# A transformer layer on one core: query units inside the first conditioning stage, with four smaller moves

## What was changed

INIT becomes eight rounds of four A units and one unit that holds the rows of two tiles for seven of the eight query blocks. `early_unit` multiplies it as soon as its two tiles are modulated, and adds up the seven blocks in seven banks over the eight rounds; the conditioning keeps bank 6. Each round also loads its own two tiles of x, where all of x was one load on ScalarE's queue. The bias tables are multiplied between the A units of round 0. QS is left with the gate columns, now a whole unit, one query unit and four A units. The stages KVS, RNN, CMB and NEXT take their A units in pairs after two G units. The split of MRG's second unit is issued at the end of RNN, and the residual x is loaded in four pieces in CMB. Sixteen small loads become a few packed ones. The diff, cut to its core:

```diff
-INIT = Stage("AAAAAAAA", 4, 0, 0, 0)
-QS = Stage("GGAGGAGGAGGA", 1, INIT.r_end, 1, INIT.a_end)
-KVS = Stage("GAGAGAGA", 3, QS.r_end, QS.g_end, QS.a_end)
-RNN = Stage("GAGAGAGA", 4, KVS.r_end, KVS.g_end, KVS.a_end)
+INIT = Stage("AAAAG" * 7 + "GAAAA", 1, 0, 0, 0)
+EARLY = 7
+QS = Stage("GAAGAA", 1, INIT.r_end, INIT.g_end, INIT.a_end)
+KVS = Stage("GGAAGGAA", 3, QS.r_end, QS.g_end, QS.a_end)
+RNN = Stage("GGAAGGAA", 4, KVS.r_end, KVS.g_end, KVS.a_end)
...
-CMB = Stage("GAGAGAGA", 4, MRG.r_end, MRG.g_end, RNN.a_end)
+CMB = Stage("GGAAGGAA", 4, MRG.r_end, MRG.g_end, RNN.a_end)
...
-NEXT = Stage("GAGAGAGA", 3, FIRST.r_end, FIRST.g_end, FIRST.a_end)
+NEXT = Stage("GGAAGGAA", 3, FIRST.r_end, FIRST.g_end, FIRST.a_end)
...
-                load(INIT, 0, pos, first=pos < RAW_SLOTS)
-            with sp.Fori(1, INIT.n) as i:
-                for pos in range(INIT.U):
-                    load(INIT, i, pos)
+                if pos in INIT.A:
+                    load(INIT, 0, pos, first=pos < RAW_SLOTS)
+                else:
+                    q = pos // 5
+                    sp.dma_start(xt[:, 2 * q:2 * q + 2, :], a["x"][:, 2 * q:2 * q + 2, :]).then_inc(x_in[q % 2], 16)
+                    s, k = INIT.raw(0, pos)
+                    sp.wait_ge(raw_used[s], k)
+                    sp.dma_start(raw[:, s, 0:EARLY * 2 * P], a["w_units"][pos][:, 0:EARLY * 2 * P]).then_inc(raw_in[s], 16)
             for st_ in (QS, KVS, RNN, MRG, CMB, OUT, FIRST, NEXT, FIN[0], FOUT[0], FIN[1], FOUT[1]):
+                if st_.n == 1:
+                    for pos in range(st_.U):
+                        load(st_, 0, pos)
+                    continue
...
-            for n, (dst, v) in enumerate(((condp, 0.0), (f32(whi[0][:]), 0.0), (f32(wlo[0][:]), 0.0), (selt, 0.0), (rel1[32:33, :], 1.0),
+            for n, (dst, v) in enumerate(((condp, 0.0), (selt, 0.0), (rel1[32:33, :], 1.0),
                            (w2b, 0.0), (wcur, 0.0), (ones, 1.0 / D), (epst, EPS), (gs, 0.0))):
                 one(pool.memset(dst if isinstance(dst, bass.AP) else dst[:], v), pool_set, n + 1)
             pool.wait_ge(bias_ok, 1)
+            pool.dma_start(relrow.rearrange("(h y) -> h y", h=H), rrow[:]).then_inc(relrow_out, 16)
+            pool.wait_ge(relrow_out, 16)
...
-            pool.dma_start(z[:], a["x"]).then_inc(z_in, 16)
-            with pool.Fori(1, DC // 2) as i:
+            for i in range(1, DC // 2):
                 for n in range(2):
                     pool.wait_ge(m_add, i * 2 + (n - 1))
                     pool.dma_start(mgl[:, n], src[i * 2 + n]).then_inc(mgl_in[n], 16)
+                if i < 5:
+                    four = slice(4 * i - 4, 4 * i)
+                    pool.dma_start(z[:, four, :], a["x"][:, four, :]).then_inc(z_in[i - 1], 16)
...
                     for q in range(4):
-                        ins = pe.matmul(bank[6 + u // 4 % 2][32 * q:32 * q + 32, :], condp[:, 4 * q + u % 4, :],
+                        ins = pe.matmul(bank[6][32 * q:32 * q + 32, :], condp[:, 4 * q + u % 4, :],
                                         raw[:, s, q * 512:(q + 1) * 512], start=u % 4 == 0, stop=u % 4 == 3)
                     ins.then_inc(raw_used[s], 1)
 
             def a_turn(q):
 
                 pe.wait_ge(ada_cp, q + 1)
-                after(pe, ada_out, q)
                 for e in range(4):
-                    ins = pe.matmul(bank[4][:, 16 * e:16 * e + NSEQ], adp[:, e, :], selq[:], start=True, stop=True)
+                    ins = pe.matmul(bank[6][:, 16 * e:16 * e + NSEQ], adp[:, e, :], selq[:], start=True, stop=True)
                 ins.then_inc(ada_t, 1)
...
-                if kc == 0 and group > 1:
-                    pe.wait_ge(ada_cp, 8 + group - 1)
+                if kc == 0:
+                    pe.wait_ge(ada_cp, 8 + group - 1) if group > 1 else pe.wait_ge(ada_out, 8)
...
+
+            def a_parts(st_, i, u):
+
+                if u % 2:
+                    a_part(st_, i, u - 1)
+                    a_part(st_, i, u)
...
+            pe.wait_ge(t_in, 32)
+            pe.wait_ge(pool_set, 3)
+            pe.matmul(bank[5][0:H, 0:RV], rel1[:], ohr[:, 4:4 + RV], start=True, stop=True)
             pe.wait_ge(cond_ok, 1)
 
-            def init(i):
-                for m in range(2):
-                    a_units(INIT, i, range(4 * m, 4 * m + 4))
-                    if isinstance(i, int) and m == 0:
-                        pe.wait_ge(a_in, 32)
-                    a_turn(quad(i, m))
-
-            steps(pe, INIT.n, init)
...
-            pe.wait_ge(pool_set, N_POOL)
-            pe.wait_ge(dve_set, 1)
-            pe.matmul(bank[5][0:H, 0:RV], rel1[:], ohr[:, 4:4 + RV], start=True, stop=True)
-            for s in range(DEC_S):
-                pe.matmul(bank[2][:, 0:PAST + DEC_S], selt[:, s, :], ohr[:, 3 - s:3 - s + PAST + DEC_S],
-                          start=s == 0, stop=s == 3)
...
-            pe.wait_ge(glo_done, 1)
-            three((whi[0], wlo[0]), DC, [(0, 0, *X, 0, True, True)], lambda kk: kk % 2 == 0 and pe.wait_ge(mod_lo, kk // 2 + 1)).then_inc(unit_done, 1)
-
-            def plain(st_, i, j, ready=None):
+
+            def early_unit(q):
+
+                pe.wait_ge(mod_lo, q + 1)
+                s, k = INIT.rawG(0, q)
+                pe.wait_ge(raw_used[s], k + 1)
+                wt = (whi[q % 2], wlo[q % 2])
+                for u in range(EARLY):
+                    for c in range(2):
+                        n = (c * EARLY + u) * P
+                        ins = step(bank[EARLY_BANK[u]][:, 0:T], wt, slice(n, n + P), X, 2 * q + c, q + c == 0, q + c == 8)
+                ins.then_inc(unit_done, 1)
+
+            def table(u):
+
+                if u == 2:
+                    for s in range(DEC_S):
+                        ins = pe.matmul(bank[3][:, 0:NCMP], selt[:, s, :],
+                                        ohr[:, 34 - s:34 - s + STRIDE * NCMP:STRIDE], start=s == 0, stop=s == 3)
+                    ins.then_inc(bias_mm, 1)
+                    return
+                for s in (2 * u, 2 * u + 1):
...
+            for q in range(8):
+                if q:
+                    pe.wait_ge(ada_out, q)
+                    a_units(INIT, 0, range(4 * q, 4 * q + 4))
+                else:
+                    for u in range(4):
+                        a_units(INIT, 0, (u,))
+                        if u == 0:
+                            pe.wait_ge(dve_set, 1)
+                        if u < 3:
+                            table(u)
+                    pe.wait_ge(a_in, 16)
+                a_turn(q)
+                if q == 1:
+                    pe.wait_ge(bias_ok, 1)
+                if q:
+                    early_unit(q - 1)
+            early_unit(7)
+
+            def plain(st_, i, j, ready=None, m=P):
 
                 b = (st_.g0 + j) % 2
                 after(pe, acc_free[b], i * (len(st_.G) // 2) + (st_.g0 + j) // 2)
-                g_unit(st_, i, j, DC, [(b, 0, *X, 0, True, True)], ready)
-
-            for j in range(8):
-                plain(QS, 0, j)
-                if j % 2:
-                    a_part(QS, 0, j // 2)
+                g_unit(st_, i, j, DC, [(b, 0, *X, 0, True, True)], ready, m)
+
+            for j in range(2):
+                plain(QS, 0, j, m=6 * NP_ if j == 0 else P)
+                for u in (2 * j, 2 * j + 1):
+                    a_part(QS, 0, u)
             for i in range(KVS.n):
                 for j in range(4):
                     plain(KVS, i, j)
-                    a_part(KVS, i, j)
-
-
-            read_out(pe, 0, 0, 2, 0)
+                    a_parts(KVS, i, j)
+
+
...
-            act.dma_start(bada[:], a["b_ada"]).then_inc(a_in, 16)
-            act.dma_start(selq[:], a["selq"]).then_inc(a_in, 16)
+            act.dma_start(rel1[0:32, :], a["rel"]).then_inc(t_in, 16)
+            act.dma_start(ohr[:], a["ohr"]).then_inc(t_in, 16)
+            act.dma_start(keep[:], a["keep"]).then_inc(a_in, 16)
...
-            act.dma_start(xt[:], a["x"]).then_inc(x_in, 16)
-            small = ((lnp, "lnp"), (ident, "ident"), (ohr, "ohr"),
-                     (rel1[0:32, :], "rel"), (maskC, "mask_c"), (graw, "w_gate"), (qb, "b_q"), (kvb, "b_kv"), (gb, "b_gate"),
-                     (rb, "b_r"), (convw, "conv_w"), (lrup, "lru_p"), (cst, "conv_state"), (h0t, "rnn_h"),
-                     (btanh, "b_merge"), (ptab, "page_table"))
-            assert len(small) == N_SMALL
-            for dst, name in small:
-                act.dma_start(dst if isinstance(dst, bass.AP) else dst[:], a[name]).then_inc(b_in, 16)
+            for dst, name in ((early[:], "early"), (late[:], "late"), (gb[:], "b_gate"), (ptab[:], "page_table")):
+                act.dma_start(dst, a[name]).then_inc(b_in, 16)
...
+            for q in range(8):
+                if q == 7:
+                    split_hi(act, INIT, 0, q, EARLY * 2 * P)
+                a_copy(INIT, 0, q)
+                if q < 7:
+                    split_hi(act, INIT, 0, q, EARLY * 2 * P)
```

(170 more changed lines are left out.)

102 lines of the change are left out of this document (28 added, 74 removed).

## What the kernel has to compute

```python
def trunk_layer(x, c, attend, conv_buf, h0, lp):
    ada = jax.nn.silu(c) @ lp['w_ada'] + lp['b_ada']
    sh1, sc1, g1, sh2, sc2, g2 = [a[:, None, :] for a in jnp.split(ada, 6, axis=-1)]
    mix, states = mixer(x * (1 + sc1) + sh1, attend, conv_buf, h0, lp)
    x = layer_norm(ALPHA * x + (1 + g1) * mix, lp['ln_g'][0], lp['ln_b'][0])
    gt, up = jnp.split((x * (1 + sc2) + sh2) @ lp['w_ffn_in'], 2, axis=-1)
    f = (jax.nn.silu(gt) * up) @ lp['w_ffn_out']
    x = layer_norm(ALPHA * x + (1 + g2) * f, lp['ln_g'][1], lp['ln_b'][1])
    return x, states
...
def mixer(h, attend, conv_buf, h0, lp):
    proj = h @ lp['w_in'] + lp['b_in']
    q, kvc, kvs, kvw, nsa_g, r_x, r_y, merge_g = jnp.split(proj, cuts, axis=-1)
    ...
    o_attn = attend(q, kvc, kvs, kvw, gates) @ lp['w_attn_o']
    o_rnn = (hs * jax.nn.gelu(r_y)) @ lp['w_rnn_o']
    g_attn, g_rnn = jnp.split(jax.nn.sigmoid(merge_g), 2, axis=-1)
    out = (g_attn * o_attn + g_rnn * o_rnn) @ lp['w_out']
```

## The kernel as it stood

| | before |
|---|---|
| median of three runs | 1820.86 us (1820.76 to 1821.88) |
| profiled execution, its own time | 1826.85 us |
| its span | 1825.2 us |
| mean granted clock of TensorE | 0.975 |
| busy: PE / DVE / ACT / POOL | 97% / 48% / 37% / 9% |
| DMA over the span | 383.30 MB, mean 210 GB/s |

### Its profile

One profiled execution on the slowest core, in us unless ns is written; L12 is line 12 of the kernel. 1 busy time (PEld: TensorE's weight loads), 2 busy tenths in 40 slices (PEclk: granted clock), 3 DMA queues, 4 the chain that ended last, 5 costly groups with the idle time before them and its releaser, 6 DMA issues.

```text
span 1825.2 us, 33437 instructions
## 1 busy us (share of the span) xinstructions
PE 1766.4 (97%) x13578; PEld 1624.0 (89%) x13578; DVE 878.8 (48%) x1364; ACT 682.9 (37%) x820; POOL 163.5 (9%) x271
## 2 busy tenths in 40 slices
PE   4799999999999999999999999999999999999997
PEld 1279888888999998889988899999999999999997
DVE  1233335655555564555683334444444444444465
ACT  1122225655454453333355333333333333333334
POOL 1014002103323220000000000000000000000001
PEclk9679999999999999999989999999999999999998
DMA  9968776757545456785464764444445444443442
GB/s 360 396 229 299 277 277 243 289 200 273 174 169 196 165 172 256 301 316 209 162 252 156 276 238 161 161 147 152 165 162 203 162 161 161 161 172 131 163 163 90
DMA packets 63599, 383.30 MB, mean 210 GB/s; under 512 B 10605, under 2 KB 10989, under 8 KB 26510
## 3 DMA queue, kind: packets, MB, share of 16 engines
q1 hardware_dynamic: 51408, 346.39, 51.0%
q0 software_dynamic: 9776, 32.32, 5.3%
q10 hardware_dynamic: 2318, 3.19, 0.5%
HBM read 372.83 MB, written 9.03 MB: 209 GB/s over the span
## 4 chain that ended last, share of the span: by engine, by line
PE 89%; DMA 4%; DVE 3%; ACT 2%; ACTq 1%; issue 1%; SPq 0%; DVEq 0%
PE bank L674 27%; PE bank L676 26%; PE bank L675 25%; DMA raw<-in_w_units 4%; PE bank L717 3%; ACTq L1094 1%; PE bank L806 1%; PE bank L693 1%; PE bank L919 1%; PE bank L842 1%; PE bank L929 1%; DVE wxlo L392 0%; DVE wlo L392 0%; DVE wlo L363 0%; ACT whi L356 0%
## 5 line engine op out<-in xcount | busy, mean ns | idle before, releaser
L674 PE MATMUL bank<-xhi,wlo 128*128 128x288 f32 x2688 | 806.5, 300 | 5.6 <-DVE wlo L363 5.5
L675 PE MATMUL bank<-xlo,whi 128*128 128x288 f32 x2688 | 795.7, 296 | 0.0
L676 PE MATMUL bank<-xhi,whi 128*128 128x288 f32 x2688 | 793.0, 295 | 0.0
L363 DVE TENSOR_TENSOR wlo<-raw,whi 128x2048 fp32r<-128x2048 f32 (+1 forms) x231 | 486.7, 2107 | 447.6 <-ACT whi L356 445.6
L356 ACT CAST whi<-raw 128x2048 fp32r<-128x2048 f32 (+1 forms) x231 | 405.5, 1756 | 412.1 <-PE bank L676 314.9
L674 PEld LDWEIGHTS bank<-xhi,wlo 128*128 128x128 f32 x2688 | 506.5, 188 | 36.7 <-issue 35.7
L676 PEld LDWEIGHTS bank<-xhi,whi 128*128 128x128 f32 x2688 | 508.9, 189 | 0.0
L675 PEld LDWEIGHTS bank<-xlo,whi 128*128 128x128 f32 x2688 | 507.6, 189 | 0.6
L676 PE MATMUL bank<-hhi,whi 128*128 128x288 f32 x704 | 208.7, 296 | 0.0
L674 PE MATMUL bank<-hhi,wlo 128*128 128x288 f32 x704 | 208.4, 296 | 0.2 <-DVE wlo L363 0.2
L675 PE MATMUL bank<-hlo,whi 128*128 128x288 f32 x704 | 205.3, 292 | 0.0
(11 more groups left out here) (323 smaller groups left out, 1604.2 us busy)
## 6 DMA issues: line engine op xcount, KB each, us to landing
raw<-in_w_units SPq DMA_DIRECT2D x284, 1024.0 KB, 4.9
raw<-in_w_ffn_out_units SPq DMA_DIRECT2D x64, 704.0 KB, 4.0
mgate<-mg POOLq DMA_DIRECT2D x32, 144.0 KB, 2.4
mgl<-mgate POOLq DMA_DIRECT2D x16, 288.0 KB, 7.4
bz<-relrow POOLq DMA_DIRECT2D x16, 192.0 KB, 3.2
xt<-in_x ACTq DMA_DIRECT2D x1, 2304.0 KB, 12.8
z<-in_x POOLq DMA_DIRECT2D x1, 2304.0 KB, 10.8
out_y<-z SPq DMA_DIRECT2D x8, 288.0 KB, 2.1
```

The source lines that it names most:

```text
L363: nc.vector.tensor_tensor(wlo[e][:, 0:size], raw[:, s, 0:size], f32(whi[e][:, 0:size]), ALU.subtract).then_inc(raw_used[s], 1)
L674: pe.matmul(acc, wt[1][:, w], x[0][:, c, :], start=start, stop=False)
L675: pe.matmul(acc, wt[0][:, w], x[1][:, c, :], start=False, stop=False)
L676: return pe.matmul(acc, wt[0][:, w], x[0][:, c, :], start=False, stop=stop)
```

## Expected

The prediction took DMA to bound the kernel until 100.9 us (busy 0.97 of the time between 28.6 and 100.9 us, at 386 GB/s). Its terms, 20 + 5 + 5 + 2 = 32 us saved, gave 1788 us, range 1774 to 1806 us.

## On the chip

The kernel needs nearly the same time, 0.49% less.

| | before | after |
|---|---|---|
| median | 1820.76 us (1819.58 to 1821.88, 5 runs) | 1812.01 us (1806.98 to 1813.47, 5 runs) |
| ratio after / before | | 0.9951 (0.994 to 0.9963) |
| profiled execution, its span | 1826.85 us, 1825.2 us | 1812.15 us, 1810.3 us |
| mean granted clock | 0.975 | 0.980 |
| DMA | 383.30 MB | 383.98 MB |

The change made the kernel 8.75 us faster (0.5%) where 32 us were forecast. The two spans differ by 14.9 us, more than the medians: the profiled execution of before was 6.1 us above the median of its kernel, that of after at it. So the traces are read for where time sits, the medians for how much it is.

A forecast was written before the change was run, and what follows sets the result against it.

The forecast's parts named there:

- an earlier start of the key/value stage: Start of the key/value stage: seven query units carried into the first conditioning move it from 174.4 to 154 us, saving 20 us.
- conditioning units in pairs: Conditioning units beside two others: 28 pairs save up to 0.19 us each, 5 us in all.
- a split issued earlier: Gap at 415 to 430 us: the split moved up takes 3.2 us idle and 0.15 of the clock, some 5 us.
- the residual loaded in four pieces: Loads at 722 to 730 us: pieces ease them, 2.1 us idle, saving about 2 us.
- 14.0 us were forecast for each: Eight rounds of first conditioning: each loads 5.4 MB at 386 GB/s, 14.0 us, so loads end near 117 us.
- its way to a slower kernel: Gaps in each round keep the clock low: rounds 22 us, key/value stage at 220 us, about 1850 us; chance of slower 0.05.
- 5 of them for slots and clock: Between the end of the conditioning loads and the key/value stage: perhaps 5 us for the four slots and the clock.
- that work at under 12 us a round: TensorE in each round: about 4 us conditioning, 5.6 us query matmuls, some 2 us turning; it fits beside the loads.

## Review

### Why the prediction missed

The direction was right, and the size was not: 32 us forecast, 8.75 us measured. The forecast was a sum of 20 us from an earlier start of the key/value stage and of 5, 5 and 2 us from three small moves (conditioning units in pairs, a split issued earlier, the residual loaded in four pieces). Two steps of it failed, and they are the main causes of the miss. The three small moves alone measured no change clear of the noise (1.9 us by the medians), which is 10 to 12 of the missing 23.25 us. And the key/value stage started 12.2 us earlier and not 20 us, because one round of the first conditioning took 20.9 us where 14.0 us were forecast for each; that is 7.8 us. The rest, some 3.5 to 5.5 us, stays open. The gain that there is comes, by difference, from the query units carried into the first conditioning.

**The last of the eight rounds.** The forecast took all rounds of the first conditioning at 14.0 us each, and so put the start of the key/value stage at 154 us, 20 us earlier. Six rounds took 14.1 us from copy to copy; the last took 20.9 us, and the stage started at 162.2 us, 12.2 us earlier. The diff orders the last round with its query unit first. That unit's slot is given up only when the unit is split, the split (it began at 113.95 us) waits for a weight buffer that the early unit of two rounds before still reads, and only then is the last conditioning unit loaded into the slot; TensorE was busy 13.67 of 21.40 us. With the last round ordered like the others alone, it took 14.0 us, the stage started at 152.4 us, close to the forecast, and the kernel took 1804.55 us in place of 1812.01 us. By their intervals, 0.9919 (0.9893 to 0.9944) and 0.9951 (0.994 to 0.9963) of before, the two medians only just touch. The traces show the round itself: in three more kernels that kept the odd order it took 20.7 to 21.6 us. Even without it the kernel stayed 16.6 us above the forecast.

**The clock behind that round.** Behind the last round the last turn and two early units ran at a mean granted clock of 0.76, a mixture of the two levels (1.2 and 2.4 GHz), and took 15.9 us; with that round ordered like the others they ran at 1.00, the upper level, in 12.4 us. The lower clock came behind the round in which TensorE stood idle 7.7 of 21.4 us, the upper one behind the round with 1.4 of 14.6 us idle. The Trainium skill (TensorE: Matmul & The Clock Gate, Part 1: The HAM clock gate) says that the low clock is the state of an idle array and that activity releases it; the traces agree in direction. The forecast had named low clocks only as its way to a slower kernel. Low clocks are little of the miss: from the landing of the last conditioning weights (123.7 us) to the start of the key/value stage 38.5 us were measured, where the forecast had 37 us, 5 of them for slots and clock.

**Bytes as the reason for 14.0 us.** The number held for six rounds; its reason was not shown, so that it held is in part luck. With one seventh of the query bytes, the rest left out, the rounds took 13.5 us; had bytes alone set them, 0.79 of 5.4 MB less would have made 14.1 us into about 12.0 us. The chain of waits of the changed kernel passes through more than the loads: the first conditioning unit of a round is multiplied only behind the early unit, the query unit is loaded into its slot (5.3 us) and split by ScalarE and VectorE (3.8 us), and only then does the next round's last conditioning unit have a slot (a load of 7.3 us). With the short loads TensorE's own work took over: 59.4% of the chain, where it was 36.5%. The forecast had put that work at under 12 us a round and left it out of the pace. TensorE waited twelve times for weights in the rounds, up to 2.8 us at once and 15.1 us in all. The Trainium skill (Perfetto Trace Analysis, Optimization Strategy) says that the same gap repeating on the engine that should be full can mean too little memory for the next tile; the trace agrees as far as it goes. A fifth slot was not tried, so which of the three sets the pace, bytes, slots or TensorE, stays open.

**The terms of 5, 5 and 2 us for pairs, split and residual.** This is the larger part of the miss. With these moves alone the kernel before took 1819.68 us against 1821.54 us, and the interval of the ratio (0.9984 to 1.001) includes no change. The split and the residual were priced at the wait that each takes away, the pairs at what they save where nothing waits, and none at the wait that stands behind it.
- Pairs save 0.31 us each where nothing waits, more than the 0.19 us forecast. But in the merge's output stage TensorE waited 4.4 us for splits with pairs and 1.3 us without: 3.1 us of waiting against the 2.5 us that the eight pairs there could save. That the slots of two conditioning units come free together and late would explain it; no run shows that apart. With one at a time the changed kernel took 2.2 us more, within the spread.
- The split moved up took away the wait of 3.2 us and brought one of 3.3 us: ScalarE's gate tile waited 7.18 us for a store, with softmax and the next split behind it, and the attention's probabilities behind that. With the split put back the kernel took 1808.5 us, not slower.
- The residual in four pieces was not run alone; its 2 us stay open. With single conditioning units and the four pieces the stage waited 1.3 us, where it waited 2.1 us before.

How the medians of the parts add up is known only to some microseconds: within one kernel and series runs lay up to 11 us apart.

### What to carry to other kernels

Where a ring of slots is shared by units that are used at once and units that must first be split, follow one slot around the ring for every order that occurs, the first and the last round too: the odd round cost 6.9 us, and the stretch behind it 3.5 us more at a lower clock. Price a wait that a move takes away only after finding what the same engine waits for next: here three moves forecast at 12 us measured nothing. A rate that fits six rounds can fit for another reason than the one it was worked out from; leave the bytes out once, and look in the chain of waits at what holds the rounds then.

### What the runs showed of the hardware

TensorE's records of the same 92 matmuls took 15.90 us at a mean granted clock of 0.76 behind a round in which it was busy 13.67 of 21.40 us, and 12.40 us at 1.00 behind one in which it was busy 13.24 of 14.60 us: matmuls that waited for nothing took longer behind a round of waits. In the first six rounds DMA was busy 0.94 of the time, and taking 0.79 of 5.4 MB away shortened a round by only 4%, with TensorE's work then 59.4% of the chain of waits: a busy share of 0.94 did not mean that the rounds shrink with the bytes.
